# Output projection and MLP of layer 1 in one block, with x transposed in thirds

### What is the reference?

```python
def sq_relu_mlp(x, w_up, w_down):
    return jnp.square(jax.nn.relu(x @ w_up)) @ w_down

# per layer, for the prompt and for the sample rows alike (D_MODEL = 1024, D_FF = 4096)
x = layer_norm(ALPHA * x + mix, ln1_g, ln1_b)                        # mix: after its output projection
x = layer_norm(ALPHA * x + sq_relu_mlp(x, w_up, w_down), ln2_g, ln2_b)
```

### Which lines change?

For layer 1 the MLP no longer has a block of its own: `mlp` is cut into `mlp_tensors`, which lays out its tiles, and functions that the projection's block calls. The MLP's tiles lie over the buffers of the sample attention, which is done after the third tile. `xT` becomes three tensors, one for each chunk of tokens. Tile 0 to 3 of x are transposed and split behind the projections of tiles 5 to 8, and the first up weights are split during tile 7. The sample rows' store is issued one tile earlier, and ScalarE waits for it. GpSimd's two memsets of the MLP move behind the first ReLU, in both layers. Layer 0's MLP keeps its own block and the old order of transposes.

```diff
+        with ExitStack() as overlaid:
+            mlp_tiles = mlp_tensors(nc, cfg["mlp_name"], overlaid, (
+                "xT0_hi", "xT0_lo", "up_hi", "up_lo", "small", "dn_hi", "dn_lo", "xT1_hi", "xT1_lo", "hT0_hi", "hT0_lo", "h0", "h1", "h2",
+                "xT2_hi", "xT2_lo", "hT1_hi", "hT1_lo"))
...
+        y_ready = sem("y_ready")
+        ff = cfg["mlp"](mlp_tiles, psum, [(y_ready, n + 1) for n in range(NTT)], banks.free(NT, "y", 0))
+
+        def ahead(n):
+
+            return n - (NTT - X_AHEAD)
...
-                    if n == 5:
+                    if n == 4:
                         sp.wait_ge(ob_ready, 4)
...
                     project(n)
                     if n + 2 < NTT:
                         mix_transposes(n + 2)
+                    if ahead(n) == 0:
+                        pe.wait_ge(ob_ready, 4)
+                        for i in range(2):
+                            pe.wait_ge(*banks.free("pn", i))
+                    if ahead(n) >= 0:
+                        ff["x_transposes"](pe, ahead(n))
...
                         root(nc, act, t, rows_of(n - 1), ln_ready, log_done, rstd_ready, n - 1)
                     if n + 2 < NTT:
                         mix_out(n + 2)
+                    if ahead(n) == 0:
+                        act.wait_ge(ob_stored, 16 * HC)
+                    if 0 <= ahead(n) < X_AHEAD:
+                        ff["x_out"](act, ahead(n))
+                    if ahead(n) == 2:
+                        ff["first_up_high"](act)
...
                     statistics(dve, link, t, rows, y[0:rows, :], ln_ready)
                     if n + 2 < NTT:
                         mix_rest(n + 2)
+                    if ahead(n) >= 0:
+                        ff["x_rest"](dve, ahead(n))
                     centre_and_gain(dve, t, rows, y[0:rows, :], o, gb).then_inc(normed.sem, 1)
                     dve.wait_ge(normed.sem, normed.done(n))
-                    scale_and_shift(dve, link, t, rows, rstd_ready, n, o, bb)
+                    scale_and_shift(dve, link, t, rows, rstd_ready, n, o, bb).then_inc(y_ready, 1)
+                    if ahead(n) == 2:
+                        ff["first_up_low"](dve)
...
+            ff["emit"](block)
...
+X_AHEAD = 4
...
+    x_later = ((4, 5), (6,), (7,), (8,), (), ()) if ahead else ((4,), (5,), (6,), (7, 8), (), ())
...
-                for n in range(4):
-                    x_transposes(n)
-                pe.wait_ge(up_lo.sem, up_lo.done(0))
+            for n in range(ahead, 4):
+                x_transposes(pe, n)
+            pe.wait_ge(up_lo.sem, up_lo.done(0))
+            for b in range(UP):
+                if b % FT == 0:
+                    pe.wait_ge(x_split, 6 * (b // FT + 1))
+                if ahead and b == 2:
+                    pe.wait_ge(*cfg["bank2_free"])
+                hidden_unit(0, b)
+                for n in x_later[b]:
+                    x_transposes(pe, n)
...
+            pool.wait_ge(relu_done.sem, relu_done.done(0, 0))
+            pool.memset(acc[NT][NS:2 * NS, :], 0.0).then_inc(cleared, 1)
```

More of the change, by code:

```diff
@@ L1606, in window_sample_and_projection @@
         ob = sb("ob", [P, BD, DH])
+        mixt = [sb(f"mixt{i}", [P, D]) for i in (1, 0)][::-1]
+        mT = [[sb(f"mT{i}_{x}", [P, KT, P], F32R) for x in ("hi", "lo")] for i in range(2)]
+        wo = [sb(f"wo_{x}", [P, KT, D], F32R) for x in ("hi", "lo")]
+        y = sb("y", [P, D])
+        gb, bb = sb("gb", [P, D]), sb("bb", [P, D])
+        t = ln_tiles(sb)
         psum = [ps(f"ps_{'ttyykkss'[b]}{b}") for b in range(8)]
@@ L2461, with mlp_tensors, mlp @@
 FT = FG // P
-@own_semaphores
-def mlp(nc, env, name, cfg):
+X_AHEAD = 4
+def mlp_tensors(nc, name, sb_of, order):
+    shapes = {"acc8": ([P, D], F32), "eps": ([P, 1], F32)}
+    for x in ("hi", "lo"):
+        shapes[f"up_{x}"], shapes[f"dn_{x}"] = ([P, KT, FG], F32R), ([P, FT, D], F32R)
+        for c, (_, w) in enumerate(TOK_CHUNKS):
+            shapes[f"xT{c}_{x}"] = ([P, KT, w], F32R)
+        for i in range(2):
+            shapes[f"hT{i}_{x}"] = ([P, FT, NPAD if x == "hi" else SEQ], F32R)
+    for i in range(3):
+        shapes[f"h{i}"] = ([P, 384], F32)
+    for i in range(2):
+        for x in ("mean32", "mean", "var", "ve", "r", "a"):
+            shapes[f"{x}{i}"] = ([P, 1], F32)
+    small = [f"{x}{i}" for i in range(2) for x in ("mean32", "mean", "var", "ve", "r", "a")] + ["eps"]
+    return {nm: sb_of.enter_context(nc.sbuf_tensor(f"{name}_{nm}", *shapes[nm]))
+            for key in order for nm in (small if key == "small" else [key])}
+def mlp(nc, env, name, cfg, tiles):
     cst = env["cst"]
@@ new lines, in sem @@
+    def sem(nm):
+        return env["sems"].enter_context(nc.semaphore(f"{name}_{nm}"))
+    up_flat, dn_flat_raw = cfg["up_raw"], cfg["dn_raw"]
+    up_raw, dn_raw = up_flat.rearrange("p (k n) -> p k n", n=FG), dn_flat_raw.rearrange("p (f n) -> p f n", f=FT)
+    up, dn = ([tiles[f"{w}_{x}"] for x in ("hi", "lo")] for w in ("up", "dn"))
+    xT = [[tiles[f"xT{c}_{x}"] for x in ("hi", "lo")] for c in range(len(TOK_CHUNKS))]
+    acc = cfg["acc"] + ([tiles["acc8"][:, :]] if len(cfg["acc"]) == NT else [])
@@ new lines, in mlp @@
+    hT = [[tiles[f"hT{i}_{x}"] for x in ("hi", "lo")] for i in range(2)]
+    h = [tiles[f"h{i}"] for i in range(3)]
+    last_dn_raw = up_flat
+    last_dn = [w[:, :, :].rearrange("p k n -> p (k n)") for w in up]
+    gb, bb = up_flat[:, 0:D], up_flat[:, D:2 * D]
+    t = [{x: tiles[f"{x}{i}"] for x in ("mean32", "mean", "var", "ve", "r", "a")} for i in range(2)]
+    eps = tiles["eps"]
+    spare = xT[0][0][:, :, :].rearrange("p k t -> p (k t)")[:, 0:D]
+    ps_u, ps_d = cfg["psum"][0:4], cfg["psum"][4:8]
@@ new lines, in mlp @@
+    ahead = cfg["ahead"]
+    x_later = ((4, 5), (6,), (7,), (8,), (), ()) if ahead else ((4,), (5,), (6,), (7, 8), (), ())
+    x_loaded = [sem(f"x_loaded{i}") for i in range(len(cfg["x_ready"]), NTT)]
+    x_ready = cfg["x_ready"] + [(s, 16) for s in x_loaded]
+    stored = cfg["stored"]
+    up_loaded, dn_loaded = cfg["up_loaded"], cfg["dn_loaded"]
+    last_loaded, last_hi, last_lo = sem("last_loaded"), sem("last_hi"), sem("last_lo")
+    gb_loaded, step, cleared = sem("gb_loaded"), sem("step"), sem("cleared")
@@ new lines, in rows_of, with as32, unit, x_part @@
+    def rows_of(n):
+        return P if n < NT else NS
+    def as32(ap):
+        return ap.bitcast(F32)
+    def unit(b):
+        return b % FT, TOK_CHUNKS[b // FT]
+    def x_part(x, half, n):
+        c = min(n // 3, 2)
+        t0 = n * P - TOK_CHUNKS[c][0]
+        return xT[c][x][:, 4 * half:4 * half + 4, t0:t0 + rows_of(n)]
+    def x_transposes(pe, n):
+        rows = rows_of(n)
+        pe.wait_ge(*x_ready[n])
+        for half in range(2):
+            if n >= 2:
+                pe.wait_ge(x_split, 2 * (n - 2) + half + 1)
+            for j in range(4):
+                c = (4 * half + j) * P
+                last = pe.transpose(ps_d[2 * (n % 2) + half][:, j * P:j * P + rows], acc[n][0:rows, c:c + P], ident[0:rows, 0:rows])
+            last.then_inc(t_full, 1)
@@ new lines, in x_out, with x_rest @@
+    def x_out(act, n):
+        for half in range(2):
+            act.wait_ge(t_full, 2 * n + half + 1)
+            nc.scalar.copy(x_part(0, half, n), ps_d[2 * (n % 2) + half][:, :].rearrange("p (k t) -> p k t", t=P)[:, :, 0:rows_of(n)])\
+                .then_inc(t_free, 1)
+    def x_rest(dve, n):
+        for half in range(2):
+            dve.wait_ge(t_free, 2 * n + half + 1)
+            dve.tensor_tensor(x_part(1, half, n), ps_d[2 * (n % 2) + half][:, :].rearrange("p (k t) -> p k t", t=P)[:, :, 0:rows_of(n)],
+                              as32(x_part(0, half, n)), ALU.subtract).then_inc(x_split, 1)
@@ new lines, in first_up_high, with first_up_low, emit, _ @@
+    def first_up_high(act):
+        split_weights(act, 0, up_raw, up[0], up_loaded, None, up_hi)
+    def first_up_low(dve):
+        rest(dve, 0, up_raw, up, up_hi, up_lo)
+    def emit(block):
+        @block.sync
+        def _(sp):
+            def load_up(n):
+                sp.dma_start(up_raw[:, :, :], up_v[n]).then_inc(up_loaded, 16)
+            def load_dn(n):
+                sp.dma_start(dn_raw[:, :, :], dn_v[n]).then_inc(dn_loaded, 16)
+            for n, loaded in zip(range(NTT - len(x_loaded), NTT), x_loaded):
+                sp.dma_start(acc[n][0:rows_of(n), :], cfg["x"][n * P:n * P + rows_of(n), :]).then_inc(loaded, 16)
+            if not ahead:
+                env["sems"].clear_spent(sp)
+            with sp.Fori(0, NFG - 2) as i:
+                sp.wait_ge(up_lo.sem, up_lo.done(i))
+                load_up(i + 1)
+                sp.wait_ge(dn_lo.sem, dn_lo.done(i))
+                load_dn(i + 1)
+            sp.wait_ge(up_lo.sem, up_lo.done(NFG - 2))
+            load_up(NFG - 1)
+            sp.wait_ge(up_lo.sem, up_lo.done(NFG - 1))
+            sp.dma_start(last_dn_raw.rearrange("p (f n) -> p f n", f=FT), dn_v[NFG - 1]).then_inc(last_loaded, 16)
```

(226 more changed lines are left out.)

379 lines of the change are left out of this document (46 added, 333 removed).

### What did one profiled run look like?

One profiled execution on the slowest core, in us unless ns is written; L12 is line 12 of the kernel. 1 busy time (PEld: TensorE's weight loads), 2 busy tenths in 40 slices (PEclk: granted clock), 3 DMA queues, 4 the chain that ended last, 5 costly groups with the idle time before them and its releaser, 6 DMA issues. The chain is left out here.

```text
span 3167.5 us, 46476 instructions
## 1 busy us (share of the span) xinstructions
PE 2986.6 (94%) x18247; PEld 2636.1 (83%) x18247; DVE 1563.7 (49%) x3249; ACT 914.6 (29%) x1939; POOL 195.3 (6%) x244
## 2 busy tenths in 40 slices
PE   6998899999988988999999998999798999999998
PEld 6997687887866768989989987788678989989987
DVE  3556535345336764444344346555563444444446
ACT  3223334233333432111111114444333112112114
POOL 0000000000001111101101100000001001101100
PEclk9998899999998999999999999999899999999999
DMA  3003512444968861111111112210421101101111
GB/s 141 30 20 96 162 51 97 167 152 160 326 218 306 286 218 49 54 34 47 53 39 41 53 40 108 69 37 31 162 77 41 54 27 53 53 26 53 53 40 70
DMA packets 134426, 300.22 MB, mean 95 GB/s; under 512 B 15048, under 2 KB 63368, under 8 KB 133192
## 3 DMA queue, kind: packets, MB, share of 16 engines
q1 hardware_dynamic: 134280, 298.19, 27.6%
HBM read 260.65 MB, written 93.34 MB: 112 GB/s over the span
## 5 line engine op out<-in xcount | busy, mean ns | idle before, releaser
L2576 PE MATMUL f_ps_u<-f_xT_hi,f_up_hi 128*128 128x384 f32 (+1 forms) x1536 | 504.1, 328 | 16.0 <-DVE f_xT_lo L2763 9.0
L2576 PE MATMUL f_ps_u<-f_xT_hi,f_up_lo 128*128 128x384 f32 (+1 forms) x1536 | 503.1, 328 | 0.0
L2576 PE MATMUL f_ps_u<-f_xT_lo,f_up_hi 128*128 128x384 f32 (+1 forms) x1536 | 503.0, 327 | 0.0
L2771 DVE TENSOR_TENSOR f_hT_lo<-f_h,f_hT_hi 128x384 fp32r<-128x384 f32 (+1 forms) x192 | 146.2, 762 | 550.4 <-ACT f_hT_hi L2665 546.9
L2596 PE MATMUL f_ps_d<-f_dn_hi,f_hT_hi 128*128 128x512 f32 x1080 | 411.3, 389 | 0.8 <-DVE f_dn_lo L2756 0.8
L2596 PE MATMUL f_ps_d<-f_dn_lo,f_hT_hi 128*128 128x512 f32 (+1 forms) x1080 | 411.4, 390 | 0.0
L2596 PE MATMUL f_ps_d<-f_dn_hi,f_hT_lo 128*128 128x512 f32 x960 | 373.8, 389 | 0.0
L2576 PEld LDWEIGHTS f_ps_u<-f_xT_hi,f_up_hi 128*128 128x128 f32 x1536 | 290.6, 189 | 18.7 <-DVE f_xT_lo L2763 9.7
L2576 PEld LDWEIGHTS f_ps_u<-f_xT_lo,f_up_hi 128*128 128x128 f32 x1536 | 290.3, 189 | 1.1
L2576 PEld LDWEIGHTS f_ps_u<-f_xT_hi,f_up_lo 128*128 128x128 f32 x1536 | 290.4, 189 | 0.0
L2660 ACT ACTIVATE f_h<-f_ps_u 128x384 f32<-128x384 f32 (+1 forms) x192 | 91.0, 474 | 597.6 <-PE f_ps_u L2576 597.6
(11 more groups left out here) (482 smaller groups left out, 4795.2 us busy)
## 6 DMA issues: line engine op xcount, KB each, us to landing
w_group<-in_w_in_ab SPq DMA_DIRECT2D x9, 2048.0 KB, 11.4
sample_keys<-in_w_up SPq DMA_DIRECT2D x16, 1024.0 KB, 7.1
sample_keys<-in_w_down SPq DMA_DIRECT2D x16, 1024.0 KB, 5.1
wo<-in_w_up SPq DMA_DIRECT2D x16, 1024.0 KB, 7.0
wo<-in_w_down SPq DMA_DIRECT2D x16, 1024.0 KB, 5.0
out<-in_cache_dil_kv SPq DMA_DIRECT2D x8, 2016.0 KB
g_xn<-in_x_prompt SPq DMA_DIRECT2D x16, 512.0 KB, 3.9
sample_keys<-in_cache_dil_kv SPq DMA_DIRECT2D x8, 1024.0 KB, 7.7
```

The costliest lines, as they stand in the source:

```text
L2576: last = pe.matmul(ps_u[b % 3][:, 0:w], wp[:, k, f * P:(f + 1) * P], xp[:, k, t0:t0 + w], start=(k == 0 and q == 0), stop=(k == KT - 1 and ...
L2771: last = dve.tensor_tensor(hT[par][1][:, f, t0:end], hs[:, 0:end - t0], as32(hT[par][0][:, f, t0:end]), ALU.subtract)
```

### How long did it take before?

| | |
|---|---|
| time, median of 3 runs | 3167.96 us (3161.87 to 3170.51) |
| the profiled execution: its time, its span | 3169.26 us, 3167.5 us |
| TensorE matmul busy (PE) | 2986.6 us, 94% |
| VectorE busy (DVE) | 1563.7 us, 49% |
| ScalarE busy (ACT) | 914.6 us, 29% |
| GpSimd busy (POOL) | 195.3 us, 6% |
| mean granted TensorE clock | 0.971 |

### Faster or slower?

About level: a run takes 0.45% less time than it did.

The changed kernel takes 3156.11 us (median of 7 runs, 3146.55 to 3159.97); the kernel before, timed beside it, 3169.26 us (7 runs, 3161.87 to 3172.64). The ratio is 0.9955 with a 95% interval of 0.9943 to 0.9967, or 14.3 us less (3169.26 x 0.0045); the two medians are 13.15 us apart.

A forecast was written before the change was run, and what follows sets the result against it. TensorE was taken to set the pace on both sides of the boundary; 11 us of idle time removed, 1.6 us from transposes and about 2 us from the clock sum to 15 us, giving 3153 us, range 3145 to 3161 us.

The forecast's parts named there:

- The direction: Whole kernel: faster by over 0.3% with chance 0.85, within 0.3% with 0.12, slower with 0.03.
- the mechanism: Boundary from layer 1's projections to its MLP: early transposes and splits remove most of TensorE's 16.2 us of idle time.
- Idle time removed: TensorE's waits at the boundary: 16.2 us less 5 (about 2 for the low part, 3 for other waits), or 11.
- Transposes: Tiles 0 to 3, moved behind the projections: 1.03 us a tile, 4.1 us in place of 5.7, 1.6 us back.
- Clock: Up units after the boundary no longer start at the low granted clock: about 2 us gained.
- The step that failed: Whole kernel: the 15 us lie all on TensorE's path, with no term for time lost outside the boundary.
- GpSimd's memsets: Behind the first ReLU in either layer: first square delayed about 1 us, nothing charged as the down product comes much later.
- The way to no gain: Boundary: last four LayerNorms held up, first up unit waits for the ninth; kernel near 3170 us; within 0.3% had 0.12.

### Why was the prediction right, and where its steps were off?

The forecast was 3153 us, between 3145 and 3161; the median is 3156.11 us, and the ratio to the kernel before makes 14.3 us less (the medians 13.15), against 15 us in the forecast's sum. The direction and the mechanism held; the sum came out near by luck, because its misses cancel: the boundary gave 18.4 us where 15 were forecast, and 3.6 us were lost elsewhere, which the sum had no term for.

**The main cause.** TensorE used to stand still between layer 1's projections and its MLP, for 16.2 us in the profiled execution, and ran part of the transposes and of two up units at a granted clock of 0.50 around it. With tiles 0 to 3 of x transposed and split behind the last projections, the first up unit starts 2.4 us after the projections in place of 17.4, and from the start of the projection phase's LayerNorms the first down product comes 18.4 us earlier. With the MLP put back into its own block, but x in thirds, the moved memsets and the earlier store kept, the kernel took 1.0004 times the time of before (0.9991 to 1.0016). With the blocks joined but no transposes ahead it took 1.0002 times (0.9987 to 1.0017): TensorE then waits 6.5 us for VectorE, which is busy with the ninth LayerNorm. Joining alone brings the first down product 3.8 us forward, which the loop takes back; the early transposes and splits bring the other 14.6.

**Idle time removed.** The forecast left 5 us of the 16.2: 2 for the low part of the up weights, 3 for the splits of later tiles. Measured were 1.6 and 1.9 us. The first is where the forecast put it: ScalarE rounds the up weights ahead of the eighth tile's root, and VectorE's 2.28 us for the low part end at the first up unit. The other 1.9 us stand ahead of the last third of x, not at tiles 4 and 5, which passed with hardly a wait. So 12.7 us went in place of 11.

**Transposes.** They were to give back 1.6 us, by 1.03 us a tile. That duration runs to the end of the tile's last transpose, while the next work starts sooner: in a stream a tile takes 0.79 us from start to start, four of them 3.2 us in place of 5.7, so 2.5 us.

**Clock.** Charged with about 2 us; the first and the third up unit took 5.83 and 5.85 us before at a mean clock of 0.71, and 4.27 and 4.26 us after at 1.00, so 3.15 us. The forecast spoke of units that start at the low clock; the first started at 1.00 and fell to 0.50 after 0.8 us. The third had been overlooked: the clock fell to 0.50 there a second time, after 2.2 us without a matmul. A wait alone does not settle it: ahead of the last third of x another wait of 2.25 us was followed by units at 1.00. With the change, the same wait of 1.9 us was followed by 1.00 in the profile of the change and by 3.4 us at 0.50 in one of a kernel with some tiles moved, so this part of the gain can differ between executions.

**The step that failed** is that nothing outside the boundary would cost time: the sum has no term for it. From the first down product to the end the changed kernel takes 3.6 us more. The MLP's tiles of layer 1 lie in a new order, with 13 small ones among them, and a group of the loop takes 47.49 us in place of 47.32. It is the place alone: with 32 bytes of padding behind the small tiles a group takes 47.32 us again, and with 96 bytes the loss at the kernel's end is gone too: from the first down product to the end it is 745.5 us, as before the change, in place of 749.1. These 3.6 us are about what the boundary gave more than forecast.

**GpSimd's memsets**, moved behind the first ReLU, were to delay the first square by about 1 us at no charge. The square starts 1.3 us after its ReLU in place of 0.1, and with the memsets moved but the block kept the kernel took 1.0004 times the time.

**The way to no gain** was that the LayerNorms are held up until the first up unit waits for the ninth. They are held up: it ends at 2379.6 us in place of 2375.3. But the first up unit had begun nine microseconds earlier, since nothing it needs comes from that tile.

### What carries over to other kernels?

Where one matmul stage follows another, look at what the first instruction of the second truly needs; here it was the up weights and three tiles of x whose LayerNorm had ended 66 us before the projections did (2302.0 against 2367.9 us), and the longest wait, 7.7 us, ran while other engines finished the last tile. Removing a barrier is worth what can be moved across it: order the helpers' work (transposes, splits) ahead of the last tile's, or most of the wait only changes its name. After a change of layout, compare the period of a steady loop that was not meant to change: 3.4 ns a matmul (176.7 in place of 173.3) did not part the ratios here (0.9955 with them, 0.9949 without, intervals that overlap) and were plain in the trace.

### What did the runs show of the hardware?

In these kernels the rate of the down product's matmuls went with how the starts of TensorE's two operands lie to each other, at equal instructions and a granted clock of 1.00. With the stationary hidden values moved by 64 bytes against the moving down weights, its 512-wide matmuls took 233 ns each in place of 227, at two different places of the hidden values (one profiled execution each, 24.26 or 24.27 us in every group of the loop, in place of 23.62 to 23.65); moved together, they took 227 ns again. What slows them was not measured. From the start of the down weights to that of the first hidden values it is two tiles of 8192 bytes and two of 12288 by the shapes in the changed kernel, all multiples of 512, and 64 bytes more in the two slow ones.

For the up product no such relation was shown: the 384-wide matmuls on the second third of x took 176.7 ns in the changed kernel and 173.1 to 173.9 ns with 32, 64 or 96 bytes of added tiles ahead of that third. How far that third lies from the up weights, with the 13 small tiles between them, no run shows.
